# Gain on kv's weights instead of on the tokens, kv in alternating halves, fewer warm-up matmuls: a hybrid decoder block on eight cores

## Chip, cores and metric

The kernel runs on the eight cores of one Trainium2 chip. Each core works on its own 128 of 1024 tokens and reads all weights itself, so no core waits for another. The metric is the device time of the slowest core in microseconds (us), as a median over executions. The profile comes from one further execution and shows the slowest core of it, here core 4.

## What is computed

All is float32. `D_MODEL` is 1024, there are 16 query heads and 4 key/value heads of 64, the window and block are 128.

```python
h = rms_norm(x, g_mix)                       # x * rsqrt(mean(x^2) + eps) * g_mix
proj = h @ w_in                              # cb, cc, cx, q, k, v, gate_c, gate_a
conv_out = (cb * causal_conv3(cc * cx)) @ w_conv_out
q, k = partial_rotary(q), partial_rotary(k)
attn_out = sliding_window_sink_attention(q, k, v, sinks) @ w_attn_out
x = x + (sigmoid(gate_c) * conv_out + sigmoid(gate_a) * attn_out) @ w_o
h = rms_norm(x, g_ffn)
x = x + (silu(h @ w_gate) * (h @ w_up)) @ w_down
return rms_norm(x, g_final)
```

A core needs keys and values for its own 128 tokens and for the 128 before them (the neighbour's), and two tokens of the neighbour's (the halo) for the convolution.

## The kernel before

**Weights.** They come as a stream of 36 chunks of 8 x 512 columns (2 MB, the last one half of that), in the order of `STREAM`: kv, cc0, cx0, q0, q1, cc1, cx1, cb0 and so on. All loads are issued by SyncE's queue in program order into six buffers `w_raw`; each is issued as soon as its buffer is free, so loads run far ahead. Chunk kv is loaded in eight parts (a row block of 128 input features each), the others in two halves.

**Split products.** A float32 product is made of three passes in a faster format. ScalarE (ACT) copies a tensor, rounded, to `..._hi`; VectorE (DVE) subtracts that from the original to get `..._lo`; TensorE (PE) accumulates hi x hi, lo x hi and hi x lo in one PSUM bank. This holds for weights (`w_hi` L704, `w_lo` L956) and for tokens (`a_hi`/`a_lo` for own tokens, `b_hi`/`b_lo` for the neighbour's, L691 and L968). One chunk is 24 matmuls of 128x512, and kv is 48, since it is multiplied with two sets of tokens.

**The start.** The normalisation's 1/rms is applied after the products, but the gain `g_mix` lies along the contracted features, so it must be in one of the factors. Before the change VectorE multiplies the transposed tokens by it (`gain_first`, L986): own tokens `h_f` give `h_g`, the neighbour's `hp_f` give `hp_g`, in halves of four row blocks. Then ScalarE and VectorE split the result. PE does 34 warm-up matmuls on zeros (L447), then kv: all eight row blocks for own tokens, then all eight for the neighbour's. It then does the halo products of cc0 (L461), which read `halo` and the unsplit weights, then chunk cc0, and in cc0's middle the sums of squares (L475) and the halo products of cx0.

The mean square of both sets of tokens is made beside that: ScalarE squares the tokens (L723), GpSimd (POOL) folds 1024 columns to 128 with three dependent adds for each set (L338), and PE's L475 sums over the partitions.

**Order.** Each engine runs its own program in the order in which the code is written, and waits on counting semaphores where it needs another. `split_low` for a chunk with a halo (cc0 here) also waits for that chunk's halo products (`halo_done`), because `w_lo` overwrites `w_raw`.

## Time and profile before

| what | value |
|---|---|
| median of 3 runs | 252.64 us (252.32 to 253.69) |
| the profiled execution's own time | 253.01 us |
| its span on the slowest core | 250.5 us |
| spans of all cores | 249.1 to 250.5 us |
| PE busy share of the span | 96% |
| VectorE, ScalarE, GpSimd busy share | 84%, 73%, 5% |
| read from HBM by the core | 76.87 MB |

The span runs from the first to the last instruction. The time holds some 2.5 us more that lie around it. In the views, PEld is the loading of TensorE's stationary operand. A matmul's record ends later than the next one begins, so the pace is read from starts, and PE's waits are seen best on PEld.

### The profile page before, as it was taken

What the parts mean: (1) busy time and instruction counts of PE and PEld (TensorE: products, weight loads), DVE (VectorE), ACT (ScalarE), POOL (GpSimd) and SP (SyncE); (2) the same over time, 40 slices, a digit from 0 to 9 for tenths busy, and PEclk for the clock granted to TensorE, in tenths of its full rate; (3) what the DMA queues carried; (4) which work ended last, traced back from release to release, by engine and by line L of the source; (5) the groups of instructions that cost most, each with busy time, mean ns of one, the idle gap of its engine ahead of it and who ended that gap; (6) DMA issues with size and microseconds to landing.
All of it is one profiled execution on the core that took longest, in us unless ns stands there. A gap on an engine that the chain in (4) does not pass through costs nothing.

```text
span 250.5 us, 3223 instructions; the slowest of 8 cores (249.1 to 250.5 us)
## 1 busy us (share of the span) xinstructions
PE 241.2 (96%) x1206; PEld 190.4 (76%) x1206; DVE 209.4 (84%) x194; ACT 183.1 (73%) x200; POOL 11.6 (5%) x28
## 2 busy tenths in 40 slices
PE   7999999999999999999999999999999999999990
PEld 6886778775777777788888877888888888887870
DVE  4592679665999999999999969999999879479772
ACT  4738399778998879859856766997776676386912
POOL 0403120220000000000000000000000000000000
PEclk9999999999999999999999999999999999999996
DMA  6999999999999999999999999999999999999102
GB/s 147 312 339 332 335 330 347 340 328 344 335 292 324 326 356 336 348 328 348 347 338 348 343 348 344 323 340 321 339 332 347 335 338 349 339 345 312 73 0 84
DMA packets 12974, 77.59 MB, mean 310 GB/s; under 512 B 1440, under 2 KB 1696, under 8 KB 4256
## 3 DMA queue, kind: packets, MB, share of 16 engines
q1 hardware_dynamic: 12672, 77.07, 92.0%
q10 hardware_dynamic: 288, 0.34, 0.4%
q8 instruction: 9, 0.15, 0.2%
q14 instruction: 5, 0.04, 0.0%
HBM read 76.87 MB, written 0.52 MB: 309 GB/s over the span
## 4 chain that ended last, share of the span: by engine, by line
PE 78%; DVE 16%; issue 2%; ACT 1%; DVEq 0%
PE proj_ps L380 37%; PE sum_ps L400 11%; PE wide_ps L380 10%; DVE w_lo L956 9%; PE sum_ps L380 4%; PE sum_ps L447 4%; PE wide_ps L400 4%; PE turn_ps L438 3%; PE sum_ps L461 1%; DVE row_max L1044 1%; DVE scores L1042 1%; PE sum_ps L543 1%; PE turn_ps L461 1%; DVE h_f L1077 1%; ACT w_hi L704 1%
## 5 line engine op out<-in xcount | busy, mean ns | idle before, releaser
L956 DVE TENSOR_TENSOR w_lo<-w_raw,w_hi 128x2048 fp32r<-128x2048 f32 (+2 forms) x82 | 162.4, 2017 | 22.2 <-ACT w_hi L704 10.8
L704 ACT ACTIVATE w_hi<-w_raw 128x2048 fp32r<-128x2048 f32 (+1 forms) x80 | 134.4, 1722 | 17.8 <-DMA w_raw<-in_w_stream 13.5
L380 PE MATMUL proj_ps<-w_hi,a_hi 128*128 128x512 f32 x160 | 44.9, 402 | 0.0
L380 PE MATMUL proj_ps<-w_hi,a_lo 128*128 128x512 f32 x160 | 43.1, 391 | 0.0
L380 PE MATMUL proj_ps<-w_lo,a_hi 128*128 128x512 f32 x160 | 43.0, 391 | 0.0
L380 PEld LDWEIGHTS proj_ps<-w_hi,a_lo 128*128 128x128 f32 x160 | 30.0, 188 | 6.7 <-DVE a_lo L968 0.2
L380 PEld LDWEIGHTS proj_ps<-w_lo,a_hi 128*128 128x128 f32 x160 | 29.9, 188 | 6.7 <-DVE w_lo L956 0.4
L380 PEld LDWEIGHTS proj_ps<-w_hi,a_hi 128*128 128x128 f32 x160 | 28.6, 188 | 7.4 <-issue 1.9
L400 PE MATMUL sum_ps<-w_hi,b_hi 128*128 128x512 f32 x44 | 17.2, 391 | 0.0
L400 PE MATMUL sum_ps<-w_hi,b_lo 128*128 128x512 f32 x44 | 17.1, 389 | 0.0
L400 PE MATMUL sum_ps<-w_lo,b_hi 128*128 128x512 f32 x44 | 12.3, 389 | 0.0
L447 PE MATMUL sum_ps<-b_hi 128*128 128x512 f32 x34 | 10.8, 490 | 1.5 <-DVE b_hi L981 1.5
L447 PEld LDWEIGHTS sum_ps<-b_hi 128*128 128x128 f32 x34 | 8.4, 250 | 3.4 <-DVE b_hi L981 1.5
L380 PE MATMUL wide_ps<-w_hi,a_hi 128*128 128x512 f32 x40 | 11.0, 397 | 0.0
L380 PE MATMUL wide_ps<-w_hi,a_lo 128*128 128x512 f32 x40 | 10.7, 390 | 0.0
L380 PE MATMUL wide_ps<-w_lo,a_hi 128*128 128x512 f32 x40 | 10.7, 390 | 0.0
L691 ACT ACTIVATE b_hi<-turn_ps 128x512 fp32r<-128x512 f32 (+1 forms) x8 | 4.5, 566 | 7.2 <-PE turn_ps L438 7.2
L400 PEld LDWEIGHTS sum_ps<-w_lo,b_hi 128*128 128x128 f32 x44 | 8.3, 188 | 1.7
L400 PEld LDWEIGHTS sum_ps<-w_hi,b_lo 128*128 128x128 f32 x44 | 8.3, 188 | 1.7
L400 PEld LDWEIGHTS sum_ps<-w_hi,b_hi 128*128 128x128 f32 x44 | 8.3, 188 | 1.7
L806 ACT ACTIVATE scores<-scores,neg_max 128x128 f32<-128x128 f32 x16 | 6.2, 391 | 3.8 <-DVE sink_arg L1050 3.7
L968 DVE TENSOR_TENSOR b_lo<-turn_ps,b_hi 128x512 fp32r<-128x512 f32 (+1 forms) x8 | 5.2, 652 | 4.3 <-ACT b_hi L691 4.3
(159 smaller groups left out, 261.9 us busy)
## 6 DMA issues: line engine op xcount, KB each, us to landing
w_raw<-in_w_stream SPq DMA_DIRECT2D x68, 1024.0 KB, 18.9
w_raw<-in_w_stream SPq DMA_DIRECT2D x12, 256.0 KB, 7.9
h_f<-in_xt_own SPq DMA_DIRECT2D x2, 256.0 KB, 4.2
hp_f<-in_xt_prev SPq DMA_DIRECT2D x2, 256.0 KB, 8.2
x<-in_x_own SPq DMA_DIRECT2D x1, 512.0 KB, 27.2
u_t<-in_g_final SPq DMA_DIRECT2D x1, 512.0 KB, 14.7
out_tokens<-x SPq DMA_DIRECT2D x1, 256.0 KB, 2.6
out_tokens<-x ACTq DMA_DIRECT2D x1, 256.0 KB, 3.5
```

The source lines that it names most:

```text
L380: last = nc.tensor.matmul(out, st[:, k, :], weights[meets_low][:, cols(k)], start=(k == 0 and j == 0), stop=(k == KT - 1 and j == len(pass ...
L400: return nc.tensor.matmul(ps[:, cols(n)], st[:, base + k, :], w[:, at:at + N], start=first, stop=final)
L438: last = nc.tensor.transpose(bank[:, j, :], src, ident)
L447: last = nc.tensor.matmul(sum_ps[:, 0:N], b_hi[:, 0, :], b_hi[:, 0:4, :], start=True, stop=True)
L461: last = nc.tensor.matmul(halo_out[HALO_OF.index(name)][rows, 0:2 * P], halo[:, k, :], w_raw[i % RAW_SLOTS][:, k * N + col:k * N + col + 2 ...
L543: last = nc.tensor.matmul(sum_ps[odd * HEAD:(odd + 1) * HEAD, 2 * g * P:2 * (g + 1) * P], v[:, own, kv_head * HEAD:(kv_head + 1) * HEAD], ...
L691: return nc.scalar.activation(dst, src, ACT.Copy, scale=scale).then_inc(done, 1)
L704: nc.scalar.activation(w_hi[i % HI_SLOTS][:, part], w_raw[i % RAW_SLOTS][:, part], ACT.Copy).then_inc(w_hi_ready, step)
L806: nc.scalar.activation(scores[g % 2][:, t, :], scores[g % 2][:, t, :], ACT.Exp, bias=neg_max[:, at], scale=SCALE, accum_out=exp_sum[:, at] ...
L956: V.tensor_tensor(lo, raw, hi.bitcast(F32), ALU.subtract).then_inc(w_lo_ready, end - first)
L968: V.tensor_tensor(dst, whole, hi.bitcast(F32), ALU.subtract).then_inc(split_lo, 1)
L1042: V.copy_predicated(s[:], take_cur[:], by_group(wide_ps[:])[:, :, 1, :]).then_inc(scores_merged, 1)
```

## The change

Chunk kv is taken out of the common path. Its gain is no longer put on the tokens: ScalarE's copy of a row block of kv's weights multiplies by the gain (`scale_kv`), and VectorE's low part is weight times gain minus the high part (`low_kv`). Tokens for kv are split straight from what is loaded, own ones into new buffers `x_hi` and `x_lo`. Own tokens with the gain (`h_g`, `a_hi`, `a_lo`) are still needed from cc0 on; they are made behind all of kv's splits. The neighbour's are not needed with the gain, except the two halo tokens, which VectorE now makes. PE's order in kv is: own row blocks 0 to 3, neighbour's 0 to 3, own 4 to 7, neighbour's 4 to 7. The load of the neighbour's first half moves ahead of kv's weight parts 4 to 7. The six adds of squares go from GpSimd to VectorE, behind kv's splits. Warm-up matmuls go from 34 to 26.

```diff
-WARM_UP = 34
+WARM_UP = 26
...
             load_turned(h_f, xt_own_d, 1, xt_loaded)
-            load_weights(0, range(1, 7))
+            load_weights(0, range(1, 4))
             load_turned(hp_f, xt_prev_d, 0, xt_prev_loaded)
-            load_weights(0, (7,))
+            load_weights(0, range(4, 8))
             load_turned(hp_f, xt_prev_d, 1, xt_prev_loaded)
...
-            k8("kv", [(kv_ps[1], OWN, ()), (kv_ps[0], PREV, ())], ready=("h0", "prev0"), steps=KT)
+            def keys_and_values():
+                hi, lo = w_hi[0], w_lo[0]
+                for half in range(2):
+                    for own, t_hi, t_lo, name in ((1, x_hi, x_lo, "x"), (0, b_hi, b_lo, "prev")):
+                        pe.wait_ge(split_hi, SPLIT[f"{name}{half}"])
+                        for k in range(4 * half, 4 * half + 4):
+                            pe.wait_ge(w_hi_ready, k + 1)
+                            nc.tensor.matmul(kv_ps[own], t_hi[:, k, :], hi[:, cols(k)], start=(k == 0), stop=False)
+                            if k % 4 == 0:
+                                pe.wait_ge(split_lo, SPLIT[f"{name}{half}"])
+                            nc.tensor.matmul(kv_ps[own], t_lo[:, k, :], hi[:, cols(k)], start=False, stop=False)
+                            pe.wait_ge(w_lo_ready, k + 1)
+                            last = nc.tensor.matmul(kv_ps[own], t_hi[:, k, :], lo[:, cols(k)], start=False,
+                                                    stop=(k == KT - 1))
+                last.then_inc(chunk_done, 1)
...
+            def scale_kv(k):
+
+                act.wait_ge(*part_loaded(0, k))
+                nc.scalar.activation(w_hi[0][:, cols(k)], w_raw[0][:, cols(k)], ACT.Copy, scale=gain[:, k:k + 1]
+                                     ).then_inc(w_hi_ready, 1)
...
+            def low_kv(k):
+
+                dve.wait_ge(w_hi_ready, k + 1)
+                V.scalar_tensor_tensor(w_lo[0][:, cols(k)], w_raw[0][:, cols(k)], gain[:, k:k + 1],
+                                       w_hi[0][:, cols(k)].bitcast(F32), ALU.mult, ALU.subtract).then_inc(w_lo_ready, 1)
...
+            for half in range(2):
+                gain_first(h_g, h_f, half, xt_loaded)
+            dve.wait_ge(setup_done, 3)
+            V.tensor_tensor(halo[:, :, 0:HALO_TOKENS], hp_f[:, :, P - HALO_TOKENS:P],
+                            gain[:, 0:KT].unsqueeze(2).to_broadcast([P, KT, HALO_TOKENS]), ALU.mult).then_inc(halo_ready, 1)
+            for half in range(2):
+                low_h(half)
+            for which in range(2):
+                dve.wait_ge(first_squared, which + 1)
+                for n, width in enumerate((N, N // 2, N // 4)):
+                    if n:
+                        dve.wait_ge(square_sums, 3 * which + n)
+                    s = token_squares[which]
+                    V.tensor_tensor(s[:, 0:width], s[:, 0:width], s[:, width:2 * width], ALU.add
+                                    ).then_inc(square_sums, 1)
```

On VectorE, these are the instructions between the fourth-last split of kv's weights and the first split of cc0's (`w_lo_50`), before the change (`q` and `u` are the storage of the tokens with the gain).

```order
L956 TENSOR_TENSOR w_lo_49<-w_raw,w_hi 128x512 [waits w_hi_ready] x4
L986 TENSOR_TENSOR u<-hp_f,first_table 128x512 [waits xt_prev_loaded0]
L956 TENSOR_TENSOR w_lo_49<-w_raw,w_hi 128x512 [waits w_hi_ready]
L968 TENSOR_TENSOR b_lo<-u,b_hi 128x512 [waits split_hi]
L986 TENSOR_TENSOR u<-hp_f,first_table 128x512 [waits xt_prev_loaded1]
L968 TENSOR_TENSOR b_lo<-u,b_hi 128x512 [waits split_hi]
L956 TENSOR_TENSOR w_lo_50<-w_raw,w_hi 128x2048 [waits w_hi_ready,halo_done] x2
```

The same place of VectorE's program after the change (`cb` and `u_t` are the storage of the squares).

```order
L993 TENSOR_TENSOR b_lo<-hp_f,b_hi 128x512 [waits split_hi]
L1011 TENSOR_TENSOR u<-h_f,first_table 128x512 [waits xt_loaded0]
L1011 TENSOR_TENSOR u<-h_f,first_table 128x512 [waits xt_loaded1]
L1040 TENSOR_TENSOR halo<-hp_f,first_table 128x8x2 [waits setup_done]
L993 TENSOR_TENSOR a_lo<-u,a_hi 128x512 [waits split_hi] x2
L1050 TENSOR_TENSOR cb<-cb 128x512 [waits first_squared]
L1050 TENSOR_TENSOR cb<-cb 128x256 [waits square_sums]
L1050 TENSOR_TENSOR cb<-cb 128x128 [waits square_sums]
L1050 TENSOR_TENSOR u_t<-u_t 128x512 [waits first_squared]
L1050 TENSOR_TENSOR u_t<-u_t 128x256 [waits square_sums]
L1050 TENSOR_TENSOR u_t<-u_t 128x128 [waits square_sums]
L981 TENSOR_TENSOR w_lo_50<-w_raw,w_hi 128x2048 [waits w_hi_ready,halo_done] x2
```

Eleven instructions now stand between kv's last token split and cc0's first weight split, where there was none.

On ScalarE, from kv's sixth weight part to the first split of cc0's weights, before the change (the squares of the own tokens, `cb<-h_f`, stand further ahead, before kv's second part).

```order
L704 ACTIVATE w_hi<-w_raw 128x512 [waits raw_loaded0_5]
L704 ACTIVATE w_hi<-w_raw 128x512 [waits raw_loaded0_6]
L704 ACTIVATE w_hi<-w_raw 128x512 [waits raw_loaded0_7]
L691 ACTIVATE b_hi<-u 128x512 [waits gained,warmed_up] x2
L691 ACTIVATE halo<-u 128x8x2 [waits setup_done]
L723 ACTIVATE u_t<-hp_f 128x1024
L704 ACTIVATE w_hi<-w_raw 128x2048 [waits raw_loaded1_0]
```

The same place after the change, from one part earlier (`L740` is `scale_kv`).

```order
L740 ACTIVATE w_hi<-w_raw,first_table 128x512 [waits raw_loaded0_4]
L740 ACTIVATE w_hi<-w_raw,first_table 128x512 [waits raw_loaded0_5]
L740 ACTIVATE w_hi<-w_raw,first_table 128x512 [waits raw_loaded0_6]
L740 ACTIVATE w_hi<-w_raw,first_table 128x512 [waits raw_loaded0_7]
L702 ACTIVATE b_hi<-hp_f 128x512 [waits xt_prev_loaded1,warmed_up]
L702 ACTIVATE a_hi<-u 128x512 [waits gained] x2
L744 ACTIVATE cb<-h_f 128x1024
L744 ACTIVATE u_t<-hp_f 128x1024
L715 ACTIVATE w_hi<-w_raw 128x2048 [waits raw_loaded1_0]
```

Both squares, and the copies of the own tokens with the gain, have moved behind the last copy for kv. The copies of the neighbour's tokens no longer wait for VectorE, and the first of them stands ahead of part 4, just above the piece shown.

## Rows read from the trace of the kernel before

**Rows 1.** The page's head, core 4

```profile
span 250.5 us, 3223 instructions; the slowest of 8 cores (249.1 to 250.5 us)
PE 241.2 (96%) x1206; PEld 190.4 (76%) x1206; DVE 209.4 (84%) x194; ACT 183.1 (73%) x200; POOL 11.6 (5%) x28
```

**Rows 2.** Chain that ended last, core 4: start us, us, engine, tile, line

```profile
1.49 10.76 PE sum_ps L447 x34
12.25 10.94 PE sum_ps L380 x48
23.19 1.86 PE wide_ps L461 x32
...
59.01 2.29 DVE w_lo L956
```

**Rows 3.** Warm-up matmuls, core 4: durations in ns, lowest, median, highest

```profile
L447 PE MATMUL sum_ps<-b_hi x34: 389/389/797, 1.5 to 11.9; 128*128 128x512 f32 x34
```

**Rows 4.** Timeline of cores 4, then 2: first halo product, last ScalarE copy

```profile
23.12 1.93 PE L461 MATMUL wide_ps<-w_raw,halo 128*32 128x256 f32 x32
245.82 0.72 ACT L691 ACTIVATE x<-tanh_c,rstd 128x512 f32<-128x512 f32 x1 [0.23 <-DVE rstd L978]
...
23.76 1.93 PE L461 MATMUL wide_ps<-w_raw,halo 128*32 128x256 f32 x32
246.46 0.72 ACT L691 ACTIVATE x<-tanh_c,rstd 128x512 f32<-128x512 f32 x1 [0.23 <-DVE rstd L978]
```

**Rows 5.** Timeline of PEld in kv on core 2, two of five waits

```profile
14.69 0.19 PEld L380 LDWEIGHTS sum_ps<-w_lo,a_hi 128*128 128x128 f32 x1 [0.93 <-DVE w_lo L956]
...
18.55 0.19 PEld L380 LDWEIGHTS sum_ps<-w_hi,b_lo 128*128 128x128 f32 x1 [0.32 <-DVE b_lo L968]
```

**Rows 6.** Timeline of ScalarE, core 4

```profile
9.36 3.80 ACT L704 ACTIVATE w_hi<-w_raw 128x512 fp32r<-128x512 f32 x6
14.10 0.63 ACT L704 ACTIVATE w_hi<-w_raw 128x512 fp32r<-128x512 f32 x1 [0.94 <-DMA w_raw<-in_w_stream]
...
19.21 1.05 ACT L723 ACTIVATE u_t<-hp_f 128x1024 f32<-128x1024 f32 x1
20.16 3.69 ACT L704 ACTIVATE w_hi<-w_raw 128x2048 fp32r<-128x2048 f32 x2
```

**Rows 7.** Timeline of VectorE, core 4

```profile
3.85 0.69 DVE L986 TENSOR_TENSOR q<-h_f,first_table 128x512 f32<-128x512 f32 x1 [2.14 <-DMA first_table<-in_first_table]
...
10.01 2.52 DVE L956 TENSOR_TENSOR w_lo<-w_raw,w_hi 128x512 fp32r<-128x512 f32 x2 [2.17 <-ACT w_hi L704]
...
13.32 2.48 DVE L956 TENSOR_TENSOR w_lo<-w_raw,w_hi 128x512 fp32r<-128x512 f32 x4
...
24.32 4.49 DVE L956 TENSOR_TENSOR w_lo<-w_raw,w_hi 128x2048 fp32r<-128x2048 f32 x2 [4.39 <-PE wide_ps L461]
```

**Rows 8.** Timeline of GpSimd, core 4

```profile
9.54 3.31 POOL L338 TENSOR_TENSOR cb<-cb 128x512 f32<-128x512 f32 x3 [8.71 <-ACT cb L723]
20.33 2.66 POOL L338 TENSOR_TENSOR u_t<-u_t 128x512 f32<-128x512 f32 x3 [7.48 <-ACT u_t L723]
```

**Rows 9.** Timeline of PEld in cc0, core 4: low pass of its first half

```profile
26.70 0.87 PEld L380 LDWEIGHTS proj_ps<-w_lo,a_hi 128*128 128x128 f32 x4
```

**Rows 10.** Timeline, core 4: cc1's weights, its halo products; core 7: cc1's second half

```profile
45.31 1.92 ACT L704 ACTIVATE w_hi<-w_raw 128x2048 fp32r<-128x2048 f32 x1 [1.83 <-DMA w_raw<-in_w_stream]
48.73 1.93 PE L461 MATMUL sum_ps<-w_raw,halo 128*32 128x256 f32 x32
...
47.38 1.91 ACT L704 ACTIVATE w_hi<-w_raw 128x2048 fp32r<-128x2048 f32 x1 [0.33 <-DMA w_raw<-in_w_stream]
```

**Rows 11.** Timeline of ScalarE near the end, core 4

```profile
212.29 1.92 ACT L704 ACTIVATE w_hi<-w_raw 128x2048 fp32r<-128x2048 f32 x1 [1.04 <-DMA w_raw<-in_w_stream]
218.14 0.69 ACT L908 ACTIVATE silu_pair<-proj_ps,rstd 128x512 f32<-128x512 f32 x1 [3.93 <-PE proj_ps L380]
219.21 3.72 ACT L704 ACTIVATE w_hi<-w_raw 128x2048 fp32r<-128x2048 f32 x2
```

More of the change, by code:

```diff
@@ L127, in block_kernel @@
         q_t = hp_f
+        at = nc.sbuf_base
         q = sb("q", [P, D])
+        x_hi = nc.alloc_sbuf_tensor_at("x_hi", [P, KT, P], F32R, offset=at)
         act_pair = sb("act_pair", [P, 2 * N])
@@ L142, in block_kernel @@
         halo = nc.alloc_sbuf_tensor_at("halo", [P, KT, HALO_COLS], F32, offset=at)
+        at = nc.sbuf_base
         tanh_c = sb("tanh_c", [P, D])
+        x_lo = nc.alloc_sbuf_tensor_at("x_lo", [P, KT, P], F32R, offset=at)
         merged = tanh_c
@@ L331, in _ @@
             G.memset(ones[:], 1.0).then_inc(ones_ready, 1)
-            for which in range(2):
-                pool.wait_ge(first_squared, which + 1)
-                for n, width in enumerate((N, N // 2, N // 4)):
-                    if n:
-                        pool.wait_ge(square_sums, 3 * which + n)
-                    s = token_squares[which]
-                    G.tensor_tensor(s[:, 0:width], s[:, 0:width], s[:, width:2 * width], ALU.add
-                                    ).then_inc(square_sums, 1)
             pool.wait_ge(table_loaded, 16)
@@ L352, in _ @@
             OWN = ((a_hi, 0, 0), (a_lo, 1, 0), (a_hi, 0, 1))
-            PREV = ((b_hi, 0, 0), (b_hi, 0, 1), (b_lo, 1, 0))
             CONV = ((b_hi, 0, 0), (b_lo, 1, 0), (b_hi, 0, 1))
@@ L485, in squares_and_halo @@
                 halo_half("cx0", 0)
-            own_k8("cc0", between=squares_and_halo)
+            own_k8("cc0", ready=("h0",), between=squares_and_halo)
             halo_half("cx0", 1)
@@ L656, in now @@
                     if p < 2:
-                        pe.wait_ge(gained, 5 + p)
+                        pe.wait_ge(gained, 3 + p)
                     else:
@@ L724, in square_first @@
                                      ).then_inc(first_squared, 1)
+            split_x(0)
+            act.wait_ge(first_table_loaded, 16)
+            scale_kv(0)
+            split_x(1)
+            for row in range(1, 4):
+                scale_kv(row)
+            split_prev(0)
+            for row in range(4, 8):
+                scale_kv(row)
+            split_prev(1)
             split_h(0)
-            split_high(0, 0, 1)
             split_h(1)
             square_first(0, h_f)
-            split_high(0, 1)
-            split_prev(0)
-            split_prev(1)
-            act.wait_ge(setup_done, 3)
-            copy(halo[:, :, 0:HALO_TOKENS], hp_g[:, :, P - HALO_TOKENS:P], halo_ready)
             square_first(1, hp_f)
@@ L890, in _ @@
             for half in range(2):
-                act.wait_ge(gained, 5 + half)
+                act.wait_ge(gained, 3 + half)
                 copy(tiles(a_hi, half), tiles(h_f, half), split_hi)
```

36 lines of the change are left out of this document (18 added, 18 removed).

## Prediction

> **What bounds the kernel now.** I read the page's head first: PE is busy for 96% of the span [rows 1]. The reader is to see that no other engine is near that, but also that this share alone doesn't say what a saved microsecond is worth. So the chain that ended last comes next. On core 4 it begins with the 34 warm-up matmuls, 10.76 us, goes on with kv's 48 matmuls, 10.94 us or 0.228 us each, then the halo products of cc0 from 23.19, all on PE, and PE stays on it until VectorE takes over at 59.01 [rows 2]. That takeover is itself released by a halo product of PE (VectorE sits idle before it), so it moves with PE. Hence the start is a serial stretch of PE, and its length counts fully, unless something later is tied to the clock on the wall and not to PE.
>
> The only such thing is the stream of weights: its loads are issued ahead and fill the memory's bandwidth whatever PE does. I tested that by comparing cores of the one execution. Core 4 starts its first halo product at 23.12, core 2 at 23.76. Their last ScalarE copies start at 245.82 and 246.46: 222.70 us later on both [rows 4]. The difference of 0.64 us at the start is carried whole to the end. So up to there the stream binds nobody; a later look, below, asks how far ahead of it PE may get.
>
> Last I read the waits inside kv. Core 4 has next to none, as its 48 matmuls at one pace show; core 2 has several, the longest 0.93 us for a low part of the weights, and one of 0.32 us for the neighbour's tokens [rows 5].
>
> **The change, part by part.**
>
> *Eight warm-up matmuls fewer.* The 34 take 10.76 us, kv's take 0.228 us each [rows 2]. At kv's pace 34 would take 7.75 us, so about 3 us of the 10.76 are early matmuls at the slow level: the longest record is 797 ns against a median of 389 [rows 3], which I read as the 1.2 and the 2.4 GHz level. The slow ones are the first and stay; what is taken away is from the fast end: 8 x 0.228 = 1.82 us. At the mean pace of all 34 (0.316 us) it would be 2.53 us, my upper bound; the lower bound is nothing, if kv's data are not there. I take 1.82. Warm-up then ends at 12.25 - 1.82 = 10.43 on core 4.
>
> *Is kv's data there by 10.43 us?* PE needs in turn: own blocks 0 to 3 (12 matmuls, 2.73 us), neighbour's 0 to 3 from 13.16, own 4 to 7 from 15.9, neighbour's 4 to 7 from 18.6. ScalarE took parts 1 to 6 back to back from 9.36, 0.63 us apart, without a wait for a load, and part 7 at 14.10 as it landed [rows 6]. So parts 1, 2, 3 had landed by 9.36, 10.0, 10.6 at the latest. All these transfers have one size, so the neighbour's first half now lands where part 4 did, by 11.3; parts 4, 5, 6 where 5, 6 and the neighbour's half did; part 7 at 14.10 as before, and the neighbour's second half one transfer (0.8 us, from part 6 at about 12.5 to part 7, two transfers) later, 14.9. From landing to the low part is one ScalarE copy, 0.63, and one VectorE subtraction, 0.69 in each row [rows 6, 7], with hand-overs 1.45 us. The operations with the gain folded in (an activation with a scale, a three-input operation) have no row of their own size; I price them as the plain ones, 0.6 to 0.7 us, and allow 0.1 us more each, which no step below would feel.
>
> The low part of block 3 is then there by 12.05, PE asks at 12.9; the neighbour's low half 12.7 against 13.4; block 7's low part 15.6 against 18.4; the neighbour's second low half 16.35 against 18.8. The narrowest margin is 0.7 us. A core whose slow level ended a microsecond sooner would be at kv by 9.4, wait up to 0.5 us, and still be ahead of core 4. So kv runs through on core 4 and ends at 21.37 instead of 23.19.
>
> *Adds off GpSimd.* Before, two of VectorE's weight subtractions took 2.52 us from 10.01, while four took 2.48 from 13.32 [rows 7]; GpSimd's adds ran from 9.54 to 12.85 [rows 8]. So each subtraction beside them cost some 0.6 us more. The Trainium skill, page "SBUF — State Buffer", section "SBUF: two separate sides", says that VectorE operations with two SBUF inputs and GpSimd operations that read SBUF take turns on a shared pair of ports, the later one blocked for the whole instruction. The trace agrees with this (1.26 against 0.62 us). By that rule this cost is gone after the change, and by the row too. On core 4 nothing of it is on PE's path, so it gives 0. On core 2 it feeds the waits of rows 5; this becomes a rival.
>
> *VectorE's queue behind kv.* This is where the change puts work that had cover before. Between kv's last token split and cc0's first weight split VectorE had nothing to do, and sat idle 4.39 us until PE's halo product released it at 24.32 [rows 7]. Now it has: two gains (0.69 each), the halo (0.2), two `a_lo` (0.69 each, and the second waits for ScalarE's copy), six dependent adds. Starting at 16.35: gains to 17.7, halo 17.9, `a_lo` to 19.2. ScalarE in the meantime: `a_hi` to 18.3, squares (1.05 each [rows 6]) to 20.4. The adds halve in width; on VectorE I scale from 0.69 for 512 columns: about 0.7, 0.45, 0.3 with the hand-over, 1.5 us per set and 3.0 for both, until 22.2. Upper bound: what they took on GpSimd, 3.31 + 2.66 = 5.97 [rows 8], until 25.2. I take the VectorE price, since the nearest row is one of the same engine and operation. Needed: PE's halo product now releases VectorE at 24.32 - 1.82 = 22.50. So it comes 0.3 us in time. What queues behind it: cc0's low part, 4.49 us for both halves; PE loads the first of it at 26.70 now [rows 9], 24.9 after, and the first half is done 22.5 + 2.3 = 24.8. The sums of squares themselves are wanted on PE by 26. ScalarE comes to cc0's weights at 20.4 instead of 20.16, while PE wants them at 23.2. The cost is 0, with 0.3 to 0.4 us of cover.
>
> *How far ahead of the stream may PE get?* The tightest place is cc1. Its first half released ScalarE at 45.31; PE reads both unsplit halves in the halo products at 48.73; the second half landed at 47.38 on core 7, the only core where ScalarE waited for it [rows 10]. Moved by 1.82, PE reads the first at 46.91 and the second about 47.9. It fits by some 0.5 us. Near the end ScalarE is released by a load at 212.29, then waits 3.93 us for PE until 218.14, and splits two parts at 219.21 without a wait for a load [rows 11]; what lands between 212.29 and 219.21 has that room, so 1.82 should fit there. So the stream takes nothing of 1.82, but little more than 2 could be had.
>
> **Sum.** -1.82 (warm-up) + 0 (kv's data) + 0 (VectorE's queue) + 0 (stream): core 4's first halo product at 21.3, its last copy at 244.0, span 248.7. The profiled execution's own time was 253.01, giving 251.2; it lies 0.37 above the median of the runs, 252.64, so against that the forecast is 250.8.
>
> **Rivals.**
> - *More is gained.* The slowest core in other executions may be one like core 2, whose kv also loses its waits (0.93 + 0.32 = 1.25 us in the two shown). For it: alternating order and no GpSimd beside it. Against: the room ahead of the stream at cc1. Gain 1.82 plus 0.5 to 1.1 of that, time 249.7 to 250.3.
> - *Data or stream takes part of it.* Kv's blocks land late, or PE meets cc1's second half at about 47.9. Margins are 0.7 and 0.5 us, landings differ by as much between cores. A load 1 us later than I place it costs 0.3 to 0.5 at once; with both, 0.6 to 1.4 of the 1.82 go. Time 251.4 to 252.2.
> - *The change gives nothing.* The stream ends when it ends, and PE's lead is taken back before the end. For it: ScalarE waits for loads until 212 [rows 11]. Against: the equal 222.70 us of rows 4, which however only test starts from 23.12 us on, not 21.3. Time 252.6.
> - *Slower: VectorE reaches cc0 too late.* If the adds cost what they did on GpSimd they end at 25.2. The point where my gain is gone is 22.5 + 0.1 + 1.82 = 24.4; at 25.2 it is a loss of 0.8, 253.4; with the neighbour's tokens landing 0.7 us later as well, 254.1. Only beyond 25.7 is it slower by more than 0.5%. Against: VectorE does the 512 wide operation in 0.69 us where GpSimd's three need 3.31.
>
> The Trainium skill, page "TensorE: Matmul & The Clock Gate", section "HAM oscillation — how this bites in real kernels", warns that idle gaps of PE bring the slow level back. Here core 2 stood still for 0.93 us within kv [rows 5] and went on at 0.23 us a matmul, so I give a fall of the clock no case of its own: it is a way into the slower one.
>
> **How the numbers follow.** A measurement of this kernel tells about 0.5% or 1.26 us, so "faster" means below 251.4. Forecast (250.3 to 251.3): 0.56. More gained: 0.08. Part taken: 0.22, nearly all above 251.4. Nothing: 0.07. Slower: 0.07. Faster is 0.56 + 0.08, less a little for edges: 0.62; same 0.31; slower 0.07. The range of 8 in 10 takes in the forecast, most of the larger gain and the partial case: 249.8 to 252.3. It covers both bounds of the warm-up term and cuts off the price of adds at GpSimd's.
>
> **What would show it.** Right: the warm-up row with 26 and about 8.9 us; kv's 48 matmuls within 11.0 us on core 4's like, and the first halo product on the slowest core at 21.3 to 21.6; each VectorE weight subtraction in kv at 0.7 us; the six adds in 3 us; the first cc0 subtraction released by PE's halo product and not preceded by work; the lag to the last ScalarE copy still 222.7 us. Wrong: a wait of PE in kv above 0.7 us, a wait of PE for `w_lo` in cc0, a wait of the halo products of cc1 for the load, or a lag above 223.

## The result, and the profile after

| | kernel before | changed kernel |
|---|---|---|
| median time | 252.89 us (20 executions) | 251.65 us (20 executions) |
| ratio of the times | 1 | 0.9958, 95% interval 0.9942 to 0.9974 |
| the profiled execution's own time | 253.01 us | 250.87 us |
| first halo product, mean of 8 cores (extremes) | 23.12 us (22.68 to 23.76) | 20.88 us (20.33 to 21.48) |
| from there to the last ScalarE copy, mean (extremes) | 222.70 us (222.64 to 222.72) | 223.77 us (222.72 to 224.88) |
| span, mean over cores and executions | 249.9 us | 248.6 us |

The medians are over all executions; the ratios, here and below, leave out executions in which one half of the chip was disturbed. The change is a gain of 0.42%, about 1.06 us, and 1.24 us by the medians. That is inside the 0.5% that I had set as the bound of "no change", while the interval keeps clear of 1. The forecast was 250.8 us, with a range of 249.8 to 252.3.

I call the last line but one of the table the lag. It splits the question in two: what was gained before cc0, and what was given back behind it.

The page's head and the row of ScalarE's weight copies, of core 1, the slowest of the profiled execution:

```profile
span 249.1 us, 3200 instructions; the slowest of 8 cores (247.8 to 249.1 us)
PE 239.4 (96%) x1198; PEld 188.5 (76%) x1198; DVE 211.7 (85%) x201; ACT 186.1 (75%) x201; POOL 5.9 (2%) x22
...
L715 ACT ACTIVATE w_hi<-w_raw 128x2048 fp32r<-128x2048 f32 (+1 forms) x72 | 130.4, 1847 | 26.7 <-DMA w_raw<-in_w_stream 22.8
```

The shares are within 2 points of those of [rows 1], with GpSimd's halved. What is new is in the last field: ScalarE now waits for loads before a weight copy for 22.8 us in all; on core 4 of before it was 13.5. The stream has come nearer. The chain that ended last (start, us, engine, tile, line) says it louder:

```profile
1.49 8.51 PE sum_ps L441 x26
...
199.48 27.22 DMA w_raw<-in_w_stream
```

Warm-up is 8.51 us against 10.76 [rows 2], and near the end the chain runs through a load of 27 us, where the chain of before has no load. It was issued when PE was through with its buffer, and took 27.2 us to land, with a median of 21.3 for loads of this size; ScalarE was there before it.

Two cores of the same execution, to be read beside [rows 4]. The timeline of core 7 (start, duration, what it is, and in brackets the idle time before it with its releaser):

```profile
21.48 1.72 PE L455 MATMUL wide_ps<-w_raw,halo 128*32 128x256 f32 x28
...
244.20 0.72 ACT L702 ACTIVATE x<-tanh_c,rstd 128x512 f32<-128x512 f32 x1 [0.23 <-DVE rstd L1003]
```

And of core 0:

```profile
20.33 1.93 PE L455 MATMUL wide_ps<-w_raw,halo 128*32 128x256 f32 x32
...
245.21 0.72 ACT L702 ACTIVATE x<-tanh_c,rstd 128x512 f32<-128x512 f32 x1 [0.23 <-DVE rstd L1003]
```

Core 7 keeps the old lag: 222.72. Core 0 began 1.15 us sooner and ended 1.01 later. Only cores 5 and 7, which began last (21.47, 21.48), have the lag of before; the six that began at 20.94 or sooner have lost 0.5 to 2.2 us on the way. No core gets to its last copy before 243.7.

The start itself went as planned. VectorE on core 1, where [rows 7] showed an idle stretch ahead of cc0's weights:

```profile
13.38 1.41 DVE L1025 SCALAR_TENSOR_TENSOR w_lo<-w_raw,first_table,w_hi 128x512 fp32r<-128x512 f32 x2 [0.39 <-ACT w_hi L740]
...
17.63 1.29 DVE L993 TENSOR_TENSOR a_lo<-u,a_hi 128x512 fp32r<-128x512 f32 x2
19.18 1.48 DVE L1050 TENSOR_TENSOR cb<-cb 128x512 f32<-128x512 f32 x3 [0.26 <-ACT cb L744]
20.57 1.48 DVE L1050 TENSOR_TENSOR u_t<-u_t 128x512 f32<-128x512 f32 x3
22.12 4.49 DVE L981 TENSOR_TENSOR w_lo<-w_raw,w_hi 128x2048 fp32r<-128x2048 f32 x2
```

A subtraction with the gain takes 0.70 us, the six adds are over 2.9 us after they began, and VectorE turns to cc0 at 22.12, without an idle moment. That is so on six of eight cores; only on cores 5 and 7 does VectorE still wait for PE's halo product (0.94 and 0.67 us).

**Where the time is given back.** Core 1 lost 1.4 us. The timeline of ScalarE, VectorE and PE's loading at 200 us shows one of the places:

```profile
201.34 1.92 ACT L715 ACTIVATE w_hi<-w_raw 128x2048 fp32r<-128x2048 f32 x1 [1.75 <-DMA w_raw<-in_w_stream]
203.17 0.67 ACT L933 ACTIVATE silu_pair<-wide_ps,rstd 128x512 f32<-128x512 f32 x1
203.74 0.59 ACT L702 ACTIVATE b_hi<-turn_ps 128x512 fp32r<-128x512 f32 x1
...
204.35 0.69 DVE L993 TENSOR_TENSOR b_lo<-turn_ps,b_hi 128x512 fp32r<-128x512 f32 x1 [2.37 <-ACT b_hi L702]
...
205.12 0.19 PEld L394 LDWEIGHTS sum_ps<-w_hi,b_hi 128*128 128x128 f32 x1 [1.02 <-ACT b_hi L702]
```

The weight part that ScalarE waits for at 201.34 is for a chunk that PE wants much later. But ScalarE works in order, and behind that copy stand a silu and the copy `b_hi` that PE wants now. PE's wait reads "for `b_hi`"; its cause is a load. At 231 us there is a wait for `act_pair` (0.76): ScalarE's copy at 226.81 waited for a load (0.41), VectorE's subtraction waited for that copy, and `act_pair` stands behind the subtraction in VectorE's queue.

Core 4 has neither the same start nor the same place: it lost 1.8 us between 46 and 57. Its timeline there, ScalarE, GpSimd, VectorE, PE:

```profile
44.66 1.92 ACT L715 ACTIVATE w_hi<-w_raw 128x2048 fp32r<-128x2048 f32 x1 [2.59 <-DMA w_raw<-in_w_stream]
46.48 0.66 ACT L702 ACTIVATE q<-proj_ps,rstd 128x512 f32<-128x512 f32 x1
...
47.22 0.42 POOL L322 TENSOR_TENSOR pt_cur<-q,table 128x128 f32<-128x128 f32 x1 [16.41 <-ACT q L702]
47.60 0.32 POOL L323 TENSOR_TENSOR pt_cur<-q,table 128x64 f32<-128x64 f32 x1
47.88 2.36 POOL L325 TENSOR_TENSOR pt_cur<-q,table 128x64 f32<-128x64 f32 x1
50.31 2.38 POOL L328 TENSOR_TENSOR q<-pt_cur 128x128 f32<-128x128 f32 x1
...
47.61 4.77 DVE L981 TENSOR_TENSOR w_lo<-w_raw,w_hi 128x2048 fp32r<-128x2048 f32 x2 [2.37 <-PE sum_ps L455]
...
52.84 0.63 PE L432 MATMUL turn_ps<-first_table,q 128*128 128x128 f32 x4 [1.54 <-POOL q L328]
```

The same stretch on core 7:

```profile
45.59 0.67 ACT L702 ACTIVATE q<-proj_ps,rstd 128x512 f32<-128x512 f32 x1
...
46.99 0.31 POOL L325 TENSOR_TENSOR pt_cur<-q,table 128x64 f32<-128x64 f32 x1
47.38 0.46 POOL L328 TENSOR_TENSOR q<-pt_cur 128x128 f32<-128x128 f32 x1
...
48.31 4.49 DVE L981 TENSOR_TENSOR w_lo<-w_raw,w_hi 128x2048 fp32r<-128x2048 f32 x2 [2.34 <-PE sum_ps L455]
```

GpSimd rotates the queries in four small steps, 1.5 us. VectorE's subtractions of cc1 are released by PE (`halo_done`), and PE now comes some 2 us sooner. The rotation is released by ScalarE's copy of q0, and that copy stands behind the high part of cc1's first half, which waits for a load. Before, on the same core:

```profile
48.91 0.46 POOL L325 TENSOR_TENSOR q<-pt_cur 128x128 f32<-128x128 f32 x1
...
49.93 4.49 DVE L956 TENSOR_TENSOR w_lo<-w_raw,w_hi 128x2048 fp32r<-128x2048 f32 x2 [2.33 <-PE sum_ps L461]
```

The rotation was over 0.56 us before the subtractions began; on the other cores this gap was 0.9 to 1.3 us. Now the subtractions begin at 47.61. On core 7 the rotation is through by 47.84. On core 4 the load came 1 us later than on core 7, and the last two steps took 2.36 and 2.38 us in place of 0.31 and 0.46, about one subtraction (2.28) each. PE waited for q (1.54 us on its own row, 1.94 on that of its loading). The Trainium skill, page "SBUF — State Buffer", section "SBUF: two separate sides", says that the port pair of VectorE and GpSimd is a lock held for a whole instruction and not a split of bandwidth; this agrees: the steps of 0.31 and 0.46 us grew to the length of one subtraction.

A third place is cc0's second half. PE reads its unsplit weights within 1 us of the first halo product. On core 3 the load landed at 22.20, and PE's loading shows

```profile
22.24 0.59 PEld L455 LDWEIGHTS wide_ps<-w_raw,halo 128*32 128x32 f32 x16 [0.72 <-DMA w_raw<-in_w_stream]
```

Behind it PE waited 0.55 us for cc0's low part. Laid beside the starts of PE's loading of before, the eight cores lost 8.6 us of lag together: 4.6 of it at 205 and 231 us (cores 0, 1 and 6), 1.8 in the collision on core 4, and most of the rest ahead of 41 us (cores 2 and 3 above all).

### The profile page after: what moved, and what is told of

It reads as the page before. It is cut to its first block, busy times and chain, and to the rows that moved or that the text cites. A ratio compares the mean times of both kernels' runs of the same rounds, so it can differ in the third digit from the quotient of the medians.

```text
span 249.1 us, 3200 instructions; the slowest of 8 cores (247.8 to 249.1 us)
## 1 busy us (share of the span) xinstructions
PE 239.4 (96%) x1198; PEld 188.5 (76%) x1198; DVE 211.7 (85%) x201; ACT 186.1 (75%) x201; POOL 5.9 (2%) x22
## 4 chain that ended last, share of the span: by engine, by line
PE 68%; DVE 13%; DMA 11%; issue 4%; ACT 1%; SPq 0%; DVEq 0%; ACTq 0%
PE proj_ps L374 35%; DMA w_raw<-in_w_stream 11%; PE sum_ps L394 8%; PE wide_ps L374 7%; DVE w_lo L981 6%; PE wide_ps L394 4%; PE sum_ps L441 3%; PE turn_ps L432 3%; PE sum_ps L474 1%; PE sum_ps L471 1%; PE sum_ps L476 1%; PE sum_ps L455 1%; DVE row_max L1088 1%; DVE scores L1086 1%; PE sum_ps L554 1%
## 5 line engine op out<-in xcount | busy, mean ns | idle before, releaser
L981 DVE TENSOR_TENSOR w_lo<-w_raw,w_hi 128x2048 fp32r<-128x2048 f32 (+2 forms) x74 | 156.1, 2147 | 17.0 <-ACT w_hi L715 9.9
L715 ACT ACTIVATE w_hi<-w_raw 128x2048 fp32r<-128x2048 f32 (+1 forms) x72 | 130.4, 1847 | 26.7 <-DMA w_raw<-in_w_stream 22.8
L441 PE MATMUL sum_ps<-b_hi 128*128 128x512 f32 x26 | 8.5, 500 | 1.5 <-DVE b_hi L1006 1.5
L441 PEld LDWEIGHTS sum_ps<-b_hi 128*128 128x128 f32 x26 | 6.5, 254 | 3.1 <-DVE b_hi L1006 1.5
L374 PEld LDWEIGHTS wide_ps<-w_hi,a_lo 128*128 128x128 f32 x40 | 7.5, 188 | 1.6
L374 PEld LDWEIGHTS wide_ps<-w_lo,a_hi 128*128 128x128 f32 x40 | 7.5, 188 | 1.6
## 6 DMA issues: line engine op xcount, KB each, us to landing
w_raw<-in_w_stream SPq DMA_DIRECT2D x68, 1024.0 KB, 21.3
```

The costliest lines, as they stand in the source:

```text
L374: last = nc.tensor.matmul(out, st[:, k, :], weights[meets_low][:, cols(k)], start=(k == 0 and j == 0), stop=(k == KT - 1 and j == len(pass ...
L441: last = nc.tensor.matmul(sum_ps[:, 0:N], b_hi[:, 0, :], b_hi[:, 0:4, :], start=True, stop=True)
L715: nc.scalar.activation(w_hi[i % HI_SLOTS][:, part], w_raw[i % RAW_SLOTS][:, part], ACT.Copy).then_inc(w_hi_ready, step)
L981: V.tensor_tensor(lo, raw, hi.bitcast(F32), ALU.subtract).then_inc(w_lo_ready, end - first)
```

## The experiments

All are variants of one of the two kernels, timed beside the kernel before. The time is the median of the executions that the ratio uses. First halo products and lags are of the eight cores of each profile.

| kernel | time us | ratio to before (95%) | first halo, mean | lag, mean | lag, extremes |
|---|---|---|---|---|---|
| changed kernel | 251.54 | 0.9958 (0.9942 to 0.9974) | 20.88 | 223.77 | 222.72, 224.88 |
| before, 26 warm-ups | 252.09 | 0.9985 (0.9967 to 1.0003) | 23.25 | 222.69 | 222.65, 222.73 |
| changed, 34 warm-ups | 252.13 | 0.9990 (0.9966 to 1.0014) | 22.64 | 223.45 | 222.68, 225.52 |
| changed, 18 warm-ups | 251.84 | 0.9976 (0.9948 to 1.0004) | 20.62 | 224.33 | 223.08, 227.34 |
| changed, adds on GpSimd | 255.01 | 1.0102 (1.0080 to 1.0124) | 20.59 | 227.59 | 227.02, 229.51 |
| before, 0.5 MB more | 254.48 | 1.0062 (1.0036 to 1.0088) | 23.24 | 223.88 | 222.68, 227.27 |
| changed, 0.5 MB more | 253.22 | 1.0005 (0.9980 to 1.0031) | 20.90 | 224.74 | 223.12, 227.29 |
| changed, g_final last | 251.70 | 0.9946 (0.9926 to 0.9965) | 20.99 | 224.39 | 222.75, 226.12 |
| changed, copies early | 251.76 | 0.9952 (0.9923 to 0.9981) | 20.83 | 223.58 | 222.86, 225.22 |
| changed, both of these | 251.12 | 0.9931 (0.9907 to 0.9956) | 20.82 | 223.77 | 222.86, 225.98 |
| before, both of these | 251.96 | 0.9964 (0.9949 to 0.9980) | 23.20 | 222.29 | 222.24, 222.34 |
| changed, 1.5 MB less | 251.59 | 0.9940 (0.9919 to 0.9961) | 20.99 | 223.11 | 222.71, 224.89 |
| both, and q0 copied first | 250.95 | 0.9919 (0.9887 to 0.9951) | 21.06 | 222.99 | 222.34, 223.39 |

**Fewer warm-ups alone, and the rest without them.**

```diff
-WARM_UP = 34
+WARM_UP = 26      (kernel before)
-WARM_UP = 26
+WARM_UP = 34      (changed kernel)
```

> The kernel before with 26 warm-up matmuls instead of 34 and nothing else. Theory 1 (PE's earlier start counts in full until the stream of weights, which keeps its own times, takes back what is beyond about 1.3 us): kv's data are late here for a PE that comes 1.8 us sooner, so PE waits in kv on every core, the first halo product comes at 21.9 to 22.6 us instead of 22.7 to 23.8, the lag from it to the last ScalarE copy stays near 222.7 on the later cores, and the time falls by 0.6 to 1.0 us, less than with the whole change. Theory 2 (only the number of warm-up matmuls matters, kv's new order buys nothing): first halo product at 21.0 to 21.9, time 1.2 us below before, as with the whole change.

> The changed kernel with the old 34 warm-up matmuls. Theory 1: kv runs without waits, so the first halo product comes at 22.1 to 23.4 us, and the lag to the last ScalarE copy is 222.7 on all eight cores, since PE is not ahead of the stream; the time is 0.2 to 0.6 us below before. Theory 3 (the loss against the forecast comes from VectorE's queue behind kv, not from the stream): cores show a wait for the low part in cc0 and lags of 223 to 225 here too, and the time is that of before or above.

Both expectations missed in part. In the kernel before, eight warm-up matmuls fewer bring the first halo product not at all forward (23.25 against 23.12), where 21.9 to 22.6 was expected, and the interval of the ratio includes 1. PE starts kv sooner and waits in it. PE's loading on core 0 of that kernel, to be set beside [rows 5]:

```profile
11.99 0.19 PEld L380 LDWEIGHTS sum_ps<-w_lo,a_hi 128*128 128x128 f32 x1 [1.03 <-DVE w_lo L956]
...
13.13 0.19 PEld L380 LDWEIGHTS sum_ps<-w_lo,a_hi 128*128 128x128 f32 x1 [0.61 <-DVE w_lo L956]
...
14.60 0.19 PEld L380 LDWEIGHTS sum_ps<-w_lo,a_hi 128*128 128x128 f32 x1 [0.94 <-DVE w_lo L956]
```

The changed kernel with 34 starts cc0 0.48 us sooner than before; both edits together 2.24. Neither is worth much alone: warm-ups were covering time in which kv's data were not there, and the new order is what makes them ready by 10 us. With 34 a lag of 222.7 was expected on all eight cores, and five have it. Cores 4 and 5 began at 21.9 and have 225.5 and 225.3, with the waits at 207 and 228 us; core 6 began at 22.05 and has 223.3. Cores 5 and 7 of the changed kernel began at 21.5 and lost nothing. So the start alone doesn't decide: when the loads land in that execution counts too.

**Still fewer warm-ups.**

```diff
-WARM_UP = 26
+WARM_UP = 18
```

> The changed kernel with 18 warm-up matmuls. Theory 1: kv now begins at 7.6 to 8.7 us and is held by its own loads, so the first halo product comes at 20.0 to 20.8 on all cores, and whatever is won there is given back to the stream: lags of 223.5 to 225, the last ScalarE copy not before 243.7, time within 0.5 us of the changed kernel. Serial theory (the stream binds nobody): another 1 us or more is won, in time too. A fall of the clock after a wait in kv would show as matmuls at twice the pace of 0.23 us, and the time would rise.

Kv now has waits again, since ScalarE and VectorE wait for its loads: on core 0 the first two waits on PE's loading are

```profile
8.96 0.19 PEld L471 LDWEIGHTS sum_ps<-w_hi,x_hi 128*128 128x128 f32 x1 [0.90 <-ACT w_hi L740]
...
9.75 0.19 PEld L476 LDWEIGHTS sum_ps<-w_lo,x_hi 128*128 128x128 f32 x1 [0.49 <-DVE w_lo L1025]
```

Eight matmuls more taken away bring 0.26 us at the first halo product, and the mean lag grows by 0.56. So 26 is about where this term ends, though the times of 26 and 18 can't be told apart.

**The adds back on GpSimd.**

```diff
-            for which in range(2):                  (VectorE's program)
+            for which in range(2):                  (GpSimd's program)
...
-                    V.tensor_tensor(s[:, 0:width], s[:, 0:width], s[:, width:2 * width], ALU.add
+                    G.tensor_tensor(s[:, 0:width], s[:, 0:width], s[:, width:2 * width], ALU.add
```

> The changed kernel with the six adds of squares back on GpSimd, at the same place of the dependences. Theory 1: the adds on VectorE were covered, so the time is within 0.4 us of the changed kernel; the adds end at about 25 us, just before PE wants the sums at about 26, and VectorE's first subtraction for cc0 beside them takes longer than 2.29 us. Theory 3 (VectorE's queue costs): 0.4 to 0.7 us faster than the changed kernel.

This expectation missed by 3 us: it is the slowest kernel of all, 255.0 us (a median of three executions). Core 2, timeline of GpSimd, VectorE and PE's loading:

```profile
19.19 2.65 POOL L341 TENSOR_TENSOR cb<-cb 128x512 f32<-128x512 f32 x3 [18.36 <-ACT cb L752]
21.80 6.49 POOL L341 TENSOR_TENSOR u_t<-u_t 128x512 f32<-128x512 f32 x3
...
21.98 5.99 DVE L989 TENSOR_TENSOR w_lo<-w_raw,w_hi 128x2048 fp32r<-128x2048 f32 x2 [3.10 <-ACT w_hi L723]
...
25.29 0.76 PEld L382 LDWEIGHTS proj_ps<-w_lo,a_hi 128*128 128x128 f32 x4 [1.63 <-DVE w_lo L989]
28.40 0.49 PEld L494 LDWEIGHTS wide_ps<-ones,cb 128*128 128x128 f32 x2 [2.35 <-issue]
```

The first three adds take 2.65 us as in [rows 8]. The second three meet VectorE's large subtractions and take 6.49, and the pair of subtractions takes 5.99, not 4.49. PE stands still twice, and then its clock falls. Stretches of core 2 (length, busy us of PE, PEld, DVE, ACT, POOL, granted clock, DMA share, GB/s):

```profile
20.00:30.00 10.00, 6.84 (x57) 4.34 (x60) 6.22 (x4) 3.92 (x4) 7.97 (x6) 0.92 0.98 344
30.00:40.00 10.00, 10.00 (x54) 6.67 (x47) 5.89 (x5) 9.84 (x12) 2.75 (x9) 0.74 1.00 330
```

PE was idle for 3.2 of 10 us, in two pieces, and in the next 10 us the granted clock is 0.74, a mixture of the 2.4 and the 1.2 GHz level. The Trainium skill, page "TensorE: Matmul & The Clock Gate", section "HAM oscillation — how this bites in real kernels", says that gaps of PE bring the slow level back; here they did. So moving the adds is not a by-product of the change: without it the rest is 1% slower than the kernel before.

**Half a megabyte more in the stream**, on both kernels: an unused load of 0.5 MB behind that of x.

```diff
+                    sp.wait_ge(turned, TURN["k"])
+                    sp.dma_start(act_pair[:], x_own_d).then_inc(extra_loaded, 16)
```

> The kernel before with 512 KB more in the stream, an unused second load of x behind the first, which makes all later weights land about 1.5 us later. Theory 1: before the change PE had some 1 to 2 us of room behind the stream near 200 us, so this costs 0.2 to 0.9 us. If the stream bound the kernel already: 1.5 us. If it binds nobody: nothing.

> The changed kernel with the same 512 KB more in the stream. Theory 1: the room is used up on the cores that are ahead, so it costs 0.9 to 1.5 us, clearly more than the same load costs before the change, and the two kernels end nearly alike. If the stream binds nobody: nothing, and the gain stays 1.2 us.

At the stream's 338 GB/s (mean from 20 to 225 us) 0.5 MB are 1.6 us. The kernel before loses 0.62%, 1.6 us: all of it, where 0.2 to 0.9 was expected. Its average core loses only 0.5 us of span (249.97 to 250.51), the slowest core of an execution 1.8 (250.65 to 252.43). The slowest of its profile, core 4, loses 1.9 us in a wait for `a_hi` at 152 us and shows the wait we know from core 1 of the changed kernel, and larger:

```profile
210.46 0.19 PEld L403 LDWEIGHTS sum_ps<-w_hi,b_hi 128*128 128x128 f32 x1 [1.91 <-ACT b_hi L694]
```

The changed kernel loses 0.47%, 1.2 us, and its average core as much of span (248.62 to 249.86). So, as an estimate, the average core of before stood about 1 us away from the stream and that of the changed kernel some 0.3. But the time is that of the worst core, and by the time the expectation missed: the load was to cost the changed kernel clearly more and to leave the two nearly alike. The changed kernel pays no more than the other, and the change is worth about as much with the load (1.3 us, 254.48 to 253.22) as without it.

**Relief near the end.** Once g_final's load is put behind the last chunk; once ScalarE's copies `b_hi` stand ahead of the last weight half of the iteration before; then both, on either kernel.

```diff
-                if i == AT["wo0"]:
-
-                    sp.wait_ge(tap_step, 2 * (TAPS - 1))
-                    sp.dma_start(g_final, g_final_d).then_inc(final_loaded, 16)
+            sp.wait_ge(tap_step, 2 * (TAPS - 1))
+            sp.dma_start(g_final, g_final_d).then_inc(final_loaded, 16)
...
-                if p and not last_pair:
-                    split_turned(act_tiles(b_hi, p - 1), f"act{p - 1}")
+                if p == 1:
+                    split_turned(act_tiles(b_hi, 0), "act0")
...
-                    split_high(AT[f"d{p - 1}"] + AHEAD)
+                    split_high(AT[f"d{p - 1}"] + AHEAD, 0, 4)
+                    split_turned(act_tiles(b_hi, p), f"act{p}")
+                    split_high(AT[f"d{p - 1}"] + AHEAD, 4)
+                if p == PAIRS - 3:
+                    split_turned(act_tiles(b_hi, p), f"act{p}")
```

> The changed kernel with the load of g_final (512 KB) moved from the middle of the stream to behind its last chunk, so that all weights from about 115 us on land 1.5 us sooner. Theory 1: the places near 205 and 231 us, where cores that are ahead wait behind a ScalarE copy that waits for a load, lose their wait; lags above 223 remain only on cores that lost time before 60 us (cc0's or cc1's second half); time 0.3 to 0.9 us below the changed kernel. Theory 3 or a loss anywhere in the start alone: no change.

> The changed kernel with one reordering on ScalarE: the copies of turned activations (b_hi for d1, d2, d3) stand ahead of the last weight half of the iteration before, so that they no longer queue behind a weight copy that waits for a load. Theory 1 with the place at 205 us: the wait of PE for b_hi there (1.0 to 1.5 us on three of eight cores) goes, part of it comes back as a wait for the weights themselves; time 0.1 to 0.6 us below the changed kernel. If this queue isn't where time is lost: no change.

> The changed kernel with both reliefs of the late stream at once: the load of g_final (0.5 MB) behind the last chunk, and ScalarE's copies of the activations (b_hi) ahead of the last weight half of the iteration before. If the microsecond of gain that is missing is lost because ScalarE's queue stands behind late weight loads at 205 and 231 us, the waits of PE for b_hi are gone and those for act_pair are smaller than with the copies alone: lags of 222.7 to 223.7 on every core, 250.6 to 251.2 us, ratio to the kernel before 0.992 to 0.9945. If it is lost for good by the early part of the stream (cc0's second half, cc1), nothing is had beyond what the changed kernel has: 251.4 to 251.9, ratio 0.995 to 0.997.

> The kernel before with the two reliefs of the late stream (g_final's load behind the last chunk; the b_hi copies ahead of the last weight half of the iteration before). Its lag is 222.7 us on all cores already, so if the two reliefs act only through late loads, nothing changes: 252.6 to 253.2, ratio 0.998 to 1.001, lags 222.6 to 222.8. If they save something of their own, as the earlier copy alone could, the ratio is 0.994 to 0.997 here too, and what they give is no part of the explanation of the change.

With g_final last alone, two cores still wait for `b_hi` (1.10 and 1.71 us). With the copies early that wait is gone on all cores. But the time hardly moves: the intervals of all three overlap that of the changed kernel. And the last control takes away what seemed left: on the kernel before the two reliefs shorten the lag on every core by 0.4 us (222.29 for 222.70), where PE waits for no late load, and give 0.36% of time, no less than the 0.27% on the changed kernel. What they give can be all their own. Measured against 222.3, the changed kernel with both still has 1.5 us of lag too much, and the lags of up to 223.7 that were expected on every core are exceeded on three. So the waits at 205 and 231 us made cores 0, 1 and 6 of the changed kernel's profile late, but to remove them doesn't bring the missing microsecond back: other cores are late there, three of them (0, 4 and 6) in the collision.

**Less stream.** 1.5 MB less behind chunk cb1: three of four row blocks in the second halves of gc1 and ao0 are not loaded, and GpSimd fills their place with a constant. The kernel leaves these weights out of what it computes; the engines' work stays.

```diff
+FILLED = ["gc1", "ao0"]
...
-                    part = eighths_of(i, step * j, step * (j + 1))
+                    part = eighths_of(i, step * j, step * (j + 1) - (3 if STREAM[i] in FILLED and j else 0))
...
+                G.memset(w_raw[i % RAW_SLOTS][:, eighths_of(i, 5, 8)], 0.01).then_inc(filled, 1)
```

> The changed kernel with 1.5 MB less in the stream: of the second halves of chunks gc1 and ao0 only one of four row blocks is loaded, and GpSimd fills the other three with a constant instead (these parts of the two weights are left out of the computation). The engines' work on them stays. Stream theory: 1.5 MB are some 5 us of the stream, so no load is late behind about 100 us: the waits of PE for b_hi at 205 and for act_pair at 231 us are gone, and the lag from the first halo product to the last copy is 222.7 us on each core that isn't held before 60 us; slowest core's span 248.3 to 248.9, 250.3 to 250.9 us, ratio 0.990 to 0.993. Rival, that the lag comes from ScalarE's or VectorE's own work and not from loads: lags stay 223.5 to 224.9 and the time 251.4 to 251.9. The two fills cost VectorE at most 2 us each where they meet its subtractions.

Here the theory is seen at work: five of eight cores are back at a lag of 222.71 to 222.76, though they start at 20.88 to 21.33, and on none is there a wait for `b_hi` or one at 231 us. So these late waits come from the loads and not from the engines' own work. But the time is that of the changed kernel, 251.59, not the 250.3 to 250.9 expected. The profiled execution took 250.79, within that, so its profile can't say what holds the median up; it does show a place that the cut doesn't reach. Core 3 has a lag of 224.89: it lost 1.7 us at 53 us, ahead of where the stream was cut, in the collision on GpSimd and VectorE. With that I went back through the profiles. PE stands still from about 51 us on for 1.8 to 2.3 us behind such a rotation on core 4 of the changed kernel, on three cores with g_final last (0, 2, 4), on three with both reliefs (0, 4, 6), on one of the changed kernel with 0.5 MB more, on this core 3, on none with 34 or 18 warm-ups or with the copies early, and on none of the kernel before in any variant. On core 6 with both reliefs it cost more than the wait. Its stretches before and behind it (columns as in the last table of stretches):

```profile
50.00:55.00 5.00, 3.08 (x15) 2.34 (x14) 2.60 (x2) 3.38 (x4) 4.63 (x7) 0.95 1.01 349
55.00:60.00 5.00, 5.00 (x29) 3.41 (x32) 0.00 (x0) 3.91 (x3) 0.00 (x0) 0.71 0.99 342
```

The granted clock fell to 0.71, and this core's last copy came 2.2 us behind that of any other.

**q0 copied first.** If the collision is to be had out of the way, the copy that releases the rotation must not stand behind a late load:

```diff
-            split_high(AT["cx0"] + AHEAD, 0, 4)
             leave_queries(0)
-            split_high(AT["cx0"] + AHEAD, 4)
+            split_high(AT["cx0"] + AHEAD)
```

> The changed kernel with the two reliefs of the late stream and with one more exchange on ScalarE: the copy of q0 out of PSUM stands ahead of the high part of cc1's first half, not behind it. In the profiles of the changed kernel and its variants, cores on which that weight half lands late (ScalarE takes it at 44.7 instead of 43.7 us) copy q0 at 46.4 and not at 45.4, so GpSimd's rotation of q0 (1.5 us) runs into VectorE's subtractions of cc1 at 47.6, two of its steps take 2.36 us each instead of 0.31 and 0.46, and TensorE stands still for 1.9 us at 51 us: on 1 of 8 cores of the changed kernel, 3 with g_final last, 2 with both reliefs plus one of 2.3 us, 1 with less stream, none of the kernel before. If this collision is what keeps the slowest core back, then here q0 is copied by 44.9 on every core, the rotation is over by 46.5, no rotation step is over 0.6 us from it, no wait of TensorE stands at 51 to 53 us, lags are 222.3 to 223.2 on all cores; 250.0 to 250.8 us, ratio to the kernel before 0.988 to 0.9925. If the slowest core is held by the stream in any case (cc0's second half, cc1's halo products, 205 to 231 us), it is as with both reliefs alone: 251.1 to 252, ratio 0.993 to 0.996.

GpSimd on core 1 of this kernel:

```profile
45.96 0.61 POOL L320 TENSOR_TENSOR pt_cur<-q,table 128x128 f32<-128x128 f32 x1 [14.23 <-ACT q L700]
...
47.20 0.46 POOL L326 TENSOR_TENSOR q<-pt_cur 128x128 f32<-128x128 f32 x1
```

This core is the latest; everywhere the rotation ends by 47.7, the subtractions begin at 47.8 or later, no step is over 0.7 us, and no wait of PE above 1 us stands at 51 to 54. The copy of q0 starts by 45.2 and the rotation ends 1.2 us later than I wrote, since q0's product itself is not done sooner. The extremes of the lag, 3.1 us apart with both reliefs, are 1.05 apart. It is the fastest kernel of the study: 250.95 us, just above the 250.0 to 250.8 expected, and 0.81% less than before (0.49 to 1.13). Beside the kernel before with both reliefs it is 1.0 us faster (251.96), with a first halo product 2.1 us sooner and a lag 0.7 us longer. Against "both" alone the intervals overlap, so that the last step by itself pays is seen in the traces and not established by the times. Nor was the kernel before run with q0 copied first, so a gain of this order's own isn't ruled out.

## Why the forecast was right and wrong

*What bounds the kernel:* right as to the start. It is a serial stretch of PE and its length counts, and the equal lags of [rows 4] were a sound test for what they covered. They said nothing on a start of 20.9.

*Eight warm-ups fewer, -1.82:* the mean core gained 2.24 at the first halo product, and the slowest 2.28 (23.76 to 21.48, forecast 21.3 to 21.6). Of this, 1.72 is that kv begins sooner (11.50 to 9.78, mean), close to the 1.82, and 0.53 that its waits went as well (11.63 to 11.10 us from kv's first matmul to the first halo product), which the rival of a larger gain had listed. The experiment with 26 warm-ups alone shows that it is not a term of its own: without the new order it is worth 0.

*Kv's data, 0:* right. With 26 warm-ups kv takes 11.09 to 11.15 us on every core, with no wait above 0.2 us, and with 18 it is held by its loads at once.

*VectorE's queue, 0:* right in its price, and nearly so in its effect. Six adds were put at 3.0 us and took 2.9; on core 1 VectorE was free at 22.1, forecast 22.2. But PE's halo product came sooner than forecast, and the 0.3 us of cover were gone: on six of eight cores the first cc0 subtraction stands right behind the adds, which the prediction had named as a sign against it. PE waits for cc0's low part on two of them, 0.17 us on core 6 and 0.55 on core 3, where the load was late as well. The rival that put their price at GpSimd's was wrong about VectorE, but the adds on GpSimd showed that there they are dearer than the 6 us I had: 9.

*The stream, 0:* this is the step that failed: it took back 1.07 us on average. The prediction had written "the stream takes nothing of 1.82, but little more than 2 could be had". In the profile the lag grew by 2.2 us at most, and the slowest core's last copy came 1.23 us sooner (246.46 to 245.23) where its start came 2.28 sooner. I had measured the room at two loads of a core or two and taken it for all. I asked whether PE meets a late load; what mattered more was who stands behind one in an engine's queue, and for whom: `b_hi` at 205, `act_pair` at 231, and q0 at 46, whose lateness moves GpSimd's rotation into VectorE's subtractions. The place was named, cc1, and the wrong half of it: I looked at PE's read of the second half, while the first half's copy held q0 back. That two engines which had been 0.6 to 1.3 us apart could now meet was a question that I had not put. And cc1 was not the only place where PE reads unsplit weights: on core 3 it was cc0's second half that landed too late, and the prediction had not looked there.

*Rivals:* what happened is nearest to the second, "data or stream takes part": 251.65 lies in its 251.4 to 252.2. But its mechanism, kv's blocks late or PE meeting cc1's second half, is not what the trace shows; neither cost PE more than 0.2 us in the profile. That its number fits is luck, as is the forecast's nearness: a start that gained 0.4 us more than forecast made up for part of the 1.07. "Nothing" and "slower" are out. The class held likeliest, "faster" with 0.62, did not come: at 251.65 the change stays just inside the bound of no change, which had 0.31.

What stays open: how much of the 1.07 us each place takes in an average execution, since each kernel has one profile. The number of cores with the collision, for one, goes from none to three between variants that don't touch it. Why 0.5 MB more costs the kernel before as much as the changed one is open too. With the collision gone and 0.4 us of the reliefs' own, the lag is still 0.7 us above the 222.3 of the kernel before with both; the trace has it in small waits, all ahead of 76 us (22 to 26, 38 to 41 and 73 to 75 us). And the median time fell by 1.24 us where the mean of each execution's longest span fell by 0.5; the spans don't say where the rest lies.

## What to carry to other kernels

A stretch that is made faster moves the instructions released by its engine, and not those that wait for a load in a full stream. So list the pairs of instructions, one released by each, that share an in-order queue or a port pair, and look at the gap between them in the old profile, on all cores; here it was 0.6 to 1.3 us beside a gain of 2.2, and the pair met where the load landed late. Put small copies that another engine waits for ahead of a copy that waits for a load. And take the room ahead of a stream from the worst core, by adding a load of known size, not from one core's waits: here 0.5 MB cost the average core 0.5 us and the slowest 1.8.

## What the runs showed of the hardware

- VectorE and GpSimd beside each other: GpSimd steps of 0.31 and 0.46 us took 2.36 and 2.38; three adds of 2.65 us took 6.49, and a VectorE pair of 4.49 us took 5.99. In proportion the small instruction pays most.
- The stream moves 338 GB/s as a mean from 20 to 225 us, with the DMA engines busy all the time, but the moment at which one load lands differs between the cores by about 1 us at 44 us into the program (ScalarE starts on cc1's first half at 43.56 on core 1, 44.66 on core 4).
- TensorE's clock after a gap: core 4 of the changed kernel, idle for 1.5 us at 51, kept its full clock; core 2 with the adds on GpSimd, idle for 3.2 us in two pieces, had 0.74 in the next 10 us. With g_final last, cores 2 and 4 were idle for 1.9 of the 5 us from 50 us on and kept their full clock; core 6 with both reliefs, idle for as long in the same 5 us, had 0.71 in the next five.
